# Two transformer blocks on one core: attention rounds of the first block joined by two

### What does this kernel compute?

```python
h  = _modulate(_rmsnorm(x, norm1_g), shift, scale)
z  = h @ w_in                                   # q, k, v, gating and convolution inputs
q, k, v = _heads(...), _heads(...), _heads(...)
kc, vc  = ...                                   # the same from the 256 context tokens
att = _neighbourhood_attention(q, k, v, kc, vc, na_rpb, rows)
y   = concat([att, spatial_gating(z), conformer_conv(z)]) @ w_out
x   = x + gate * y
...                                             # convolutional FFN, then the second block
```

### Which lines change?

The first twelve pairs go by two: a joined round has the values of the two pairs before, the scores of its two pairs, then the exponents, factors and turns of both, each at a set part of the round with fill in between. Scores and turned probabilities of a pair lie in the same two banks (0 and 1 for even pairs, 2 and 3 for odd ones). The last four pairs go singly as before. Of the late places, the scaling of pair 11 comes before its turn in the joined round, and the last step of the third pair of heads (`attended`) moves behind the convolution's last splits.

```diff
+JOINED = (AC - 1) * CBLK
+EXPONENTS_AT, FACTORS_AT, TURNS_AT = (0.12, 0.2), (0.36, 0.42), (0.6, 0.6)
...
+    def fill_to_both(first, part):
+        fill_to(first + int(2 * part), 2 * part % 1) if part < 1.0 else fill_to(first + 1, 1.0)
+
     pairs = AC * CBLK
-    for i in range(pairs + 2):
+    for i in range(0, JOINED, 2):
+        fill_until(f"q{i // CBLK}")
+        if i == 0:
+            fill_to(0, 0.2)
+        else:
+            order += [("values", i - 2), ("values", i - 1)]
+        order += [("scores", i), ("scores", i + 1)]
+        for kind, parts in (("exponents", EXPONENTS_AT), ("factors", FACTORS_AT), ("turn", TURNS_AT)):
+            for n, part in enumerate(parts):
+                fill_to_both(i, part)
+                order.append((kind, i + n))
+        fill_to_both(i, 1.0)
+    for i in range(JOINED, pairs + 2):
         if i < pairs:
             fill_until(f"q{i // CBLK}")
-            if i == 0:
-                fill_to(0, 0.2)
+        if i == JOINED:
+            order += [("values", i - 2), ("values", i - 1)]
+        if i < pairs:
             order.append(("scores", i))
         fill_to(i, 0.55)
-        if 1 <= i <= pairs:
+        if i == JOINED:
+            order.append(("exponents", i))
+        elif i <= pairs:
             order.append(("turn", i - 1))
         fill_to(i, 1.0)
-        if i >= 2:
+        if i >= JOINED + 2:
             order.append(("values", i - 2))
...
+        def scores_at(i):
+
+            return 2 * (i % 2) if i < JOINED else 0
+
+        def turned_at(i):
+
+            return 2 * (i % 2) if i < JOINED else 2
...
-                freed[0] = freed[1] = (s_exp, 2 * i + 2)
+                freed[at] = freed[at + 1] = (s_exp, 2 * i + 2)
...
-                freed[2] = freed[3] = (s_copied, i + 1)
+                freed[at] = freed[at + 1] = (s_copied, i + 1)
...
-                if group != "a1":
-                    prepare(t + 4)
+                prepare(t + 4)
...
-                    if of[0] == 0:
-                        prepare(W["v0"] + 1)
...
+                elif kind == "exponents":
+                    exponents(of[0])
...
+                elif kind == "factors":
+                    normalised(of[0])
...
+                elif kind == "factors":
+                    weight_factors(of[0])
```

More of the change, by code:

```diff
@@ L318, in two_blocks @@
         bank = [banks[:, b, :] for b in range(8)]
-        score_banks, turned_banks = banks[:, 0:2, :], banks[:, 2:4, :]
         with ExitStack() as modulated:
@@ L584, in two_blocks, with both_banks @@
         PAIRS = [(c, b) for c in range(AC) for b in range(CBLK)]
+        def scores_at(i):
+            return 2 * (i % 2) if i < JOINED else 0
+        def turned_at(i):
+            return 2 * (i % 2) if i < JOINED else 2
+        def both_banks(at):
+            return banks[:, at:at + 2, :]
         def last_two_bank(n, half):
@@ L968, in scores @@
                 e.wait_ge(s_k, 2 * c + 2)
+                at = scores_at(i)
                 for n in range(2):
-                    free(n)
+                    free(at + n)
                 span = slice(SPAN_START[b] * ROWS, (SPAN_START[b] + SPAN) * ROWS)
                 for n, part in enumerate((low, high)):
-                    e.matmul(bank[n][:, 0:ROWS * SPAN], q_loc[part, c, b * P:(b + 1) * P], k_loc[part, c, span], start=True, stop=True)
+                    e.matmul(bank[at + n][:, 0:ROWS * SPAN], q_loc[part, c, b * P:(b + 1) * P], k_loc[part, c, span], start=True, stop=True)
                 for n, part in enumerate((low, high)):
-                    e.matmul(bank[n][:, ROWS * SPAN:T], q_loc[part, c, b * P:(b + 1) * P], k_ctx[part, c, :], start=True,
+                    e.matmul(bank[at + n][:, ROWS * SPAN:T], q_loc[part, c, b * P:(b + 1) * P], k_ctx[part, c, :], start=True,
                              stop=True).then_inc(s_scores, 1)
-                freed[0] = freed[1] = (s_exp, 2 * i + 2)
+                freed[at] = freed[at + 1] = (s_exp, 2 * i + 2)
             def turn_over(i):
-                u = i % 2
+                u, at = i % 2, turned_at(i)
                 for n in range(2):
-                    free(2 + n)
+                    free(at + n)
                     e.wait_ge(s_probs, 2 * i + n + 1)
                     for s in range(T // P):
-                        done = e.transpose(bank[2 + n][:, s * P:(s + 1) * P], probs[u][:, n, s * P:(s + 1) * P], identity)
+                        done = e.transpose(bank[at + n][:, s * P:(s + 1) * P], probs[u][:, n, s * P:(s + 1) * P], identity)
                 done.then_inc(s_over, 1)
-                freed[2] = freed[3] = (s_copied, i + 1)
+                freed[at] = freed[at + 1] = (s_copied, i + 1)
             def weighted(i):
@@ L1588, in exponents @@
                 for n in range(2):
-                    e.activation(probs[u][:, n, :], bank[n][:, :], ACT.Exp, bias=soft[:, u, n:n + 1],
+                    e.activation(probs[u][:, n, :], bank[scores_at(i) + n][:, :], ACT.Exp, bias=soft[:, u, n:n + 1],
                                  accum_out=soft[:, u, 2 + n:3 + n]).then_inc(s_exp, 1)
@@ L1601, in copy_over @@
                     e.wait_ge(s_values, 2 * (i - 1))
-                e.activation(probs_t[i % 2][:, :, :], turned_banks[:, :, :], ACT.Copy).then_inc(s_copied, 1)
+                e.activation(probs_t[i % 2][:, :, :], both_banks(turned_at(i)), ACT.Copy).then_inc(s_copied, 1)
             def attended(i):
@@ L1660, in scalar_program @@
                 if kind == "scores":
-                    if of[0] == 0:
-                        exponents(0)
-                    elif of[0] not in (LAST_HEADS, LAST_HEADS + 1):
+                    if of[0] > LAST_HEADS + 1:
                         normalised(of[0] - 1)
@@ L1666, in scalar_program @@
                             prepare(W["out"] + AMONG_LAST_ROUNDS[0] + 4)
+                elif kind == "exponents":
+                    exponents(of[0])
+                    if of[0] == LAST_HEADS:
+                        mixed_hi(2)
+                        mixed_hi(3)
+                        normalised(LAST_HEADS)
+                elif kind == "factors":
+                    normalised(of[0])
                 elif kind == "turn":
@@ L1670, in scalar_program @@
                         prepare(W["out"] + AMONG_LAST_ROUNDS[1] + 4)
-                    else:
+                    elif of[0] >= LAST_HEADS:
                         exponents(of[0] + 1)
-                    if of[0] == 0:
-                        prepare(W["v0"] + 1)
-                    if of[0] == LAST_HEADS - 1:
-                        mixed_hi(2)
-                        mixed_hi(3)
                     copy_over(of[0])
-                    if of[0] == LAST_HEADS - 1:
-                        normalised(LAST_HEADS)
                 elif kind == "values":
-                    attended(of[0])
+                    if of[0] != LAST_HEADS - 1:
+                        attended(of[0])
                 elif kind == "product":
@@ L1706, in scalar_program @@
                     e.activation(group_std[:, :], bank[of[1]][:, 0:CC * TT * 2], ACT.Sqrt, bias=col("eps")).then_inc(s_groot, 1)
-                    normalised(LAST_HEADS - 1)
                 elif kind == "group_spread":
@@ L1714, in scalar_program @@
                     split_hi(cv_acc[:, c, :], h_hi[:, AC + SC + c, :], s_mix_hi)
+                    if c == CC - 1:
+                        attended(LAST_HEADS - 1)
                 elif kind == "out":
@@ L2266, in softmax @@
                 u, v = i % 2, SPAN_OFFS.index(SPAN_START[b] - WIN * b)
-                local = score_banks[:, :, 0:ROWS * SPAN]
+                both = both_banks(scores_at(i))
+                local = both[:, :, 0:ROWS * SPAN]
                 e.wait_ge(s_bias[c % 2], 16 * (c // 2 + 1))
@@ L2271, in softmax @@
                 then()
-                e.reduce_max(soft[:, u, 0:2], score_banks[:, :, :], AX.X, negate=True).then_inc(s_max, 1)
+                e.reduce_max(soft[:, u, 0:2], both[:, :, :], AX.X, negate=True).then_inc(s_max, 1)
             def weight_factors(i):
@@ L2333, in vector_program @@
                         low(W["q3"] + 4)
-                    elif of[0] and of[0] != LAST_HEADS + 1:
+                    elif of[0] > LAST_HEADS + 1:
                         weight_factors(of[0] - 1)
@@ L2350, in vector_program @@
                 elif kind == "values":
-                    attended_lo(of[0])
+                    if of[0] != LAST_HEADS - 1:
+                        attended_lo(of[0])
                 elif kind in ("product", "context"):
@@ L2375, in vector_program @@
                 elif kind == "group_square":
-                    weight_factors(LAST_HEADS - 1)
                     e.wait_ge(s_groot, 1)
@@ L2390, in vector_program @@
                         mixed_lo(5, cv_acc[:, 1, :])
+                        attended_lo(LAST_HEADS - 1)
                     if last:
```

### What does the profiler show before the change?

How to read it: one execution, slowest core, us unless ns; L and a number is a source line. 1 busy time by engine, 2 the same in 40 slices (tenths; PEclk the granted TensorE clock), 3 DMA queues, 4 the chain that set the end, 5 groups by cost and what they waited for, 6 DMA issues and landing times.

```text
span 1344.0 us, 17461 instructions
## 1 busy us (share of the span) xinstructions
PE 1328.5 (99%) x6892; PEld 1105.3 (82%) x6892; DVE 826.2 (61%) x1171; ACT 628.5 (47%) x911; POOL 54.6 (4%) x73
## 2 busy tenths in 40 slices
PE   9999999999999999999999999999999999999998
PEld 7787877888888888889988778788898888888886
DVE  5679875685554443334535544444877866666897
ACT  6646768453333333223424555333734333434764
POOL 0000000000001111111000000000000500000000
PEclk9999999999999999999999999999999999999999
DMA  9834412323357677776232212233604625333764
GB/s 375 312 124 149 147 49 86 136 95 141 141 188 190 176 191 178 197 187 170 90 110 66 76 63 71 71 95 116 197 17 168 263 94 141 110 97 115 220 205 139
DMA packets 55152, 193.46 MB, mean 144 GB/s; under 512 B 6368, under 2 KB 8672, under 8 KB 53664
## 3 DMA queue, kind: packets, MB, share of 16 engines
q1 hardware_dynamic: 46448, 156.04, 34.8%
q0 software_dynamic: 8624, 36.31, 10.8%
HBM read 184.46 MB, written 28.05 MB: 158 GB/s over the span
## 4 chain that ended last, share of the span: by engine, by line
PE 92%; DVE 4%; ACT 2%; issue 1%; DMA 0%; SPq 0%; DVEq 0%; ACTq 0%
PE banks L681 25%; PE banks L685 25%; PE banks L682 25%; PE banks L1438 3%; PE banks L1437 3%; PE banks L1436 3%; PE banks L1002 1%; PE banks L845 1%; PE banks L856 1%; PE banks L985 1%; PE banks L848 1%; PE banks L1257 1%; PE banks L1293 1%; DVE w_lo L2079 1%; PE banks L973 1%
## 5 line engine op out<-in xcount | busy, mean ns | idle before, releaser
L681 PE MATMUL banks<-h_hi,w_hi 128*128 128x512 f32 (+1 forms) x1248 | 469.7, 378 | 1.0 <-DVE w_lo L2079 0.5
L682 PE MATMUL banks<-h_hi,w_lo 128*128 128x512 f32 (+1 forms) x1248 | 465.2, 374 | 0.0
L685 PE MATMUL banks<-h_lo,w_hi 128*128 128x512 f32 (+1 forms) x1248 | 460.4, 375 | 0.8 <-DVE h_lo L2433 0.2
L2079 DVE TENSOR_TENSOR w_lo<-raw_w,w_hi 128x1024 fp32r<-128x1024 f32 (+2 forms) x215 | 252.4, 1180 | 238.5 <-ACT w_hi L1474 238.3
L1474 ACT ACTIVATE w_hi<-raw_w 128x1024 fp32r<-128x1024 f32 (+2 forms) x215 | 214.6, 1003 | 193.2 <-PE banks L685 168.7
L681 PEld LDWEIGHTS banks<-h_hi,w_hi 128*128 128x128 f32 x1248 | 234.8, 188 | 47.7 <-issue 6.1
L682 PEld LDWEIGHTS banks<-h_hi,w_lo 128*128 128x128 f32 x1248 | 235.0, 188 | 40.5
L685 PEld LDWEIGHTS banks<-h_lo,w_hi 128*128 128x128 f32 x1248 | 231.4, 188 | 44.9 <-DVE h_lo L2433 1.7
L681 PE MATMUL banks<-a_hi,w_hi 128*128 128x512 f32 (+1 forms) x198 | 72.5, 366 | 0.0
L682 PE MATMUL banks<-a_hi,w_lo 128*128 128x512 f32 (+1 forms) x198 | 72.3, 365 | 0.0
L685 PE MATMUL banks<-a_lo,w_hi 128*128 128x512 f32 (+1 forms) x198 | 72.3, 365 | 0.0
(11 more groups left out here) (353 smaller groups left out, 1911.6 us busy)
## 6 DMA issues: line engine op xcount, KB each, us to landing
raw_w<-in_w_ffn_up SPq DMA_DIRECT2D x44, 512.0 KB, 4.4
raw_w<-in_w_up SPq DMA_DIRECT2D x44, 512.0 KB, 4.0
down_sums<-in_w_down POOLq DMA_DIRECT2D x40, 512.0 KB, 5.3
raw_w<-down_sums SPq DMA_DIRECT2D x25, 512.0 KB, 4.2
raw_w<-in_ada_rows SPq DMA_DIRECT2D x24, 512.0 KB, 4.1
early<-in_ada_turned SPq DMA_DIRECT2D x8, 1024.0 KB, 17.9
raw_w<-in_w_gates SPq DMA_DIRECT2D x16, 512.0 KB, 3.2
raw_w<-in_w_ffn_down SPq DMA_DIRECT2D x16, 448.0 KB, 4.1
```

What stands on the lines that cost most here:

```text
L681: e.matmul(dst, lhs_hi, rhs_hi, start=first, stop=False)
L682: e.matmul(dst, lhs_lo, rhs_hi, start=False, stop=False)
L685: return e.matmul(dst, lhs_hi, rhs_lo, start=False, stop=last)
L2079: e.tensor_tensor(lo[:, 0:n], raw[:, i % RAW, 0:n], hi[:, 0:n].bitcast(F32), ALU.subtract).then_inc(s_lo, 1)
```

### How fast was the old version?

| | |
|---|---|
| time, median of 3 runs | 1345.29 us (1345.13 to 1345.72) |
| span of the profiled execution | 1344.0 us |
| TensorE matmul busy | 1328.5 us (99%) |
| VectorE busy | 826.2 us (61%) |
| ScalarE busy | 628.5 us (47%) |
| TensorE's share of the chain that ended last | 92% |
| scores of the first pair start | 89.3 us |
| values of the last pair end, about | 250 us |

### What did the forecast say?

TensorE was taken to bound the kernel, busy 99% of the span. Fewer crossings (-1.6 us), a vanished wait for exponents (-1.0) and new waits (+0.6) summed to -2.0 us: 1343.3 us, range 1340.0 to 1346.3.

### What happened to the run time?

| | before | after |
|---|---|---|
| time, median | 1345.51 us (4 runs, 1345.13 to 1345.76) | 1363.45 us (4 runs, 1363.01 to 1364.56) |
| span of the profiled execution | 1344.0 us | 1362.4 us |
| mean granted TensorE clock | 0.999 | 0.994 |

The account below looks back on a forecast made before the run.

Parts of the forecast that it names:

- the term of 0.6 us for new waits of the joined rounds: Joined rounds: both pairs' softmax at once on busy VectorE and both turns ready at 0.6 of a round add 0.6 us.
- The way to slower that I named: VectorE lags, late factors hold ScalarE's queue, six joined rounds wait 1 us each: 1348.7 us; slower by over 0.2% 0.15.
- Crossing between exact-float32 and fp32r work: TensorE, first twelve pairs: switching between the two kinds of products costs time; regrouping into fewer bursts saves it, 1.6 us.
- a burst of two pairs' values and scores: TensorE: crossing into and out of a values-and-scores burst costs 0.19 us; twelve such bursts become six.
- For the turns I had 0.08 us: TensorE: crossing into and out of a turn burst (transposes) costs 0.08 us; twelve such bursts become six.
- my 1.6 us: Saving on TensorE from six fewer bursts of each sort: 6 x 0.27 = 1.6 us.
- The 1.00 us wait of a pair's scores for the exponents before: First twelve pairs: this wait goes because the pair now has other banks, saving 1.0 us.
- The hand-over: Pair 13's scores: the 0.59 us wait for pair 12's exponents grows, values 10 and 11 cover the queries' wait; even.

### Why was the prediction wrong?

I forecast 1343.3 us and 1345.51 became 1363.45 us, outside the range (up to 1346.3 us) and on the other side.

**The main cause.** In the joined order a pair has to go from scores to turned probabilities within one joined round: TensorE had reached the first turn of a round 9.6 to 11.2 us after the start of that pair's scores in five of the six rounds (13.2 us in the other, with a wait in between), where in the single order a pair's turn came 12 to 16 us after them. The chain in between holds a reciprocal of 0.16 us that stands in VectorE's queue behind convolution taps and weight tiles, and starts 5.4 us after the exponents are done in the second joined round. It holds the scaling at the head of ScalarE's queue, and TensorE waits. With the reciprocals of the twelve pairs moved to GpSimd, idle there, and no other work of the other engines moved, the kernel took 1350.09 us: of the 17.9 us lost about 13 came back, and the waits before the turns fell from 10.5 to 1.6 us. Before the change, too, a reciprocal could be that late (100.7 us for exponents that ended at 94.9 us), and the longer way to the turn covered it.

**The step that failed** is the term of 0.6 us for new waits of the joined rounds. The waits before the turns came to 10.5 us, where 0.30 us had been, and those for VectorE's gating work to 3.5 us, where 0.71 us had been; all of TensorE's idle time from the first scores to pair 13 grew by 12.95 us (3.29 to 16.24 us). I had read that VectorE was busy 9.79 of 10 us and that both turns come at 0.6 of a round, but had priced neither the way of one pair through the queues nor the fill that covers it. Both stood in the trace: 12.5 us from the first scores (89.32 us) to the first turn (101.78 us), which had still waited 0.30 us, and both turns were now to come at 0.6 of a joined round.

**The way to slower that I named** (late factors hold ScalarE's queue, and each of six rounds waits 1 us, 1348.7 us) was the right mechanism with too low a price; the turns alone waited 3.92, 2.85, 0.76, 2.50 and 0.46 us. I also left out that the granted clock falls to half with the long waits: four stretches that lack 1.7 us of full clock each. They come with the waits and aren't the main cause: with three of the four kept at full clock by idle products (another stretch came at the hand-over), the kernel still took 1362.32 us. How much of the 17.9 us they carry isn't separated.

**What was right in kind.** Crossing between exact-float32 and fp32r work does cost, and joining saves it. For a burst of two pairs' values and scores I had 0.19 us; the two ends of a burst measure just that, and another 0.36 us that I hadn't seen is saved within it, 0.55 us in all. For the turns I had 0.08 us, and nothing came. Together it is 2.8 us against my 1.6 us. The 1.00 us wait of a pair's scores for the exponents before went as forecast. But it needed the joining as well as the other banks: with the banks changed alone, in single rounds, the wait for the exponents went, scores waited 3.1 us for the copy out of their banks in its place, and the kernel took 1347.41 us, 2.2 us slower.

**The hand-over** to single rounds I took as even; the scores of pair 13 waited 2.29 us, where 0.59 us, and 0.69 us for the queries, had been, and a later turn waited 1.05 us more.

**What stays open.** With the reciprocals aside the joined kernel is still 4.9 us above the one before, which took 1345.20 us beside it. The gating step's wait for VectorE (2.62 us, 0.71 us before) and the hand-over (1.94 us) are seen in its trace; how much the banks take of it in joined rounds wasn't separated. Three other placements moved waits instead of removing them: turns at 0.85 gave 1360.18 us, the factors at 0.2 and 0.24 gave 1357.94 us, and turns at 0.85 with the reciprocals aside 1351.61 us. The earlier factors made the first reciprocals prompt and still left 12.7 us of the loss, so that a prompt reciprocal alone isn't enough where it is bought with other work's places in the queues.

### What carries over to other kernels?

When a change brings the ends of a chain closer together on the busiest engine, add up the chain with its places in the other engines' queues, not only its durations, and set that against the work left between; here a 0.16 us reciprocal took over 5 us. A wait for such a link blocks everything behind it in an in-order queue, so moving the consumer only changes who waits; here it helped to move the link out of the queue. Moving it ahead in that queue alone wasn't tried.

### What did the runs show of the hardware that I had not expected?

A power of -1 on a 128x2 tile took GpSimd 0.69 to 1.39 us (median 0.72 us), against 0.16 us for VectorE's reciprocal, and was still the quicker way. The granted clock went to half with waits of 2.5 to 3.9 us in the changed kernel and stayed at 1.00 after its wait of 2.29 us at the hand-over, while it fell to 0.50 after the same wait of 2.30 us in the kernel with the additional products and of 1.94 us in the one with the reciprocals on GpSimd; the length of the wait alone didn't decide it.
